# A two-layer hybrid recurrent decoder step on one core: another order in the chunk recurrence, and state additions that read 128 rows

**Profile.** One profiled execution on the slowest core, in us unless ns is written; L12 is line 12 of the kernel. 1 busy time (PEld: TensorE's weight loads), 2 busy tenths in 40 slices (PEclk: granted clock), 3 DMA queues, 4 the chain that ended last, 5 costly groups with the idle time before them and its releaser, 6 DMA issues. The chain is left out here.

```text
span 1938.6 us, 35765 instructions
## 1 busy us (share of the span) xinstructions
PE 1758.2 (91%) x13446; PEld 1676.0 (86%) x13446; DVE 974.0 (50%) x2136; ACT 835.7 (43%) x1860; POOL 97.2 (5%) x165
## 2 busy tenths in 40 slices
PE   5999977887899999999889998788689999999995
PEld 4999967775699999999889997687559999999995
DVE  5275256656554444444354823666655544445444
ACT  5235545556243333333342355455544433333333
POOL 0020110003000000000002011000110000000000
PEclk8999999997799999999989999999769999999997
DMA  4321000003366333322042210000217733323211
GB/s 161 104 83 57 22 5 1 1 1 75 120 106 129 87 87 87 106 78 71 9 147 78 82 44 4 1 1 1 50 26 175 120 96 87 87 88 108 77 32 47
DMA packets 128707, 132.81 MB, mean 69 GB/s; under 512 B 32630, under 2 KB 95522, under 8 KB 128584
## 3 DMA queue, kind: packets, MB, share of 16 engines
q1 hardware_dynamic: 128584, 131.22, 25.5%
HBM read 121.53 MB, written 9.66 MB: 68 GB/s over the span
## 5 line engine op out<-in xcount | busy, mean ns | idle before, releaser
L308 PE MATMUL bank<-arena 128*128 128x272 f32 (+4 forms) x3488 | 1010.9, 290 | 26.5 <-DVE arena L352 13.2
L310 PE MATMUL bank<-arena 128*128 128x272 f32 (+4 forms) x3488 | 1008.2, 289 | 0.0
L309 PE MATMUL bank<-arena 128*128 128x272 f32 (+4 forms) x3488 | 1003.7, 288 | 0.0
L308 PEld LDWEIGHTS bank<-arena 128*128 128x128 f32 (+1 forms) x3488 | 652.1, 187 | 33.3 <-issue 16.5
L309 PEld LDWEIGHTS bank<-arena 128*128 128x128 f32 (+1 forms) x3488 | 653.2, 187 | 3.0 <-issue 2.1
L310 PEld LDWEIGHTS bank<-arena 128*128 128x128 f32 (+1 forms) x3488 | 653.0, 187 | 0.9
L352 DVE TENSOR_TENSOR arena<-sbuf,arena 128x512 fp32r<-128x512 f32 x296 | 200.9, 689 | 297.7 <-ACT arena L348 295.9
L348 ACT CAST arena<-sbuf 128x512 fp32r<-128x512 f32 x296 | 180.2, 619 | 325.9 <-PE bank L310 318.8
L3010 DVE TENSOR_TENSOR arena<-sbuf,arena 128x544 fp32r<-128x544 f32 x88 | 63.8, 725 | 141.7 <-ACT arena L2944 141.7
L2944 ACT CAST arena<-sbuf 128x544 fp32r<-128x544 f32 x88 | 57.0, 648 | 163.3 <-PE bank L310 158.3
L352 DVE TENSOR_TENSOR arena<-arena 128x512 fp32r<-128x512 f32 (+1 forms) x128 | 87.3, 702 | 77.8 <-ACT arena L348 77.3
(11 more groups left out here) (381 smaller groups left out, 1853.4 us busy)
## 6 DMA issues: line engine op xcount, KB each, us to landing
sbuf<-in_w_gate_up SPq DMA_DIRECT2D x176, 256.0 KB, 3.1
arena<-in_w_in SPq DMA_DIRECT2D x96, 256.0 KB, 2.8
sbuf<-in_w_down SPq DMA_DIRECT2D x88, 256.0 KB, 2.7
arena<-in_w_in SPq DMA_DIRECT2D x32, 260.0 KB, 2.7
sbuf<-in_w_out SPq DMA_DIRECT2D x32, 256.0 KB, 4.3
sbuf<-in_state_gdn_S SPq DMA_DIRECT2D x8, 512.0 KB, 6.0
out_s_S<-sbuf SPq DMA_DIRECT2D x8, 512.0 KB
arena<-in_x_prompt SPq DMA_DIRECT2D x4, 512.0 KB, 7.2
```

The costliest lines, as they stand in the source:

```text
L308: pe.matmul(out, wH, hH, start=first, stop=False)
L309: pe.matmul(out, wH, hL, start=False, stop=False)
L310: return pe.matmul(out, wL, hH, start=False, stop=last)
```

**Starting point.**

| | us |
|---|---|
| median of 3 runs | 1944.32 (1939.85 to 1944.51) |
| the profiled execution | 1940.42 |
| its span, first to last instruction | 1938.6 |
| TensorE busy | 1758.2 (91%) |
| VectorE busy | 974.0 (50%) |
| ScalarE busy | 835.7 (43%) |
| GpSimd busy | 97.2 (5%) |
| mean granted clock of TensorE | 0.945 |

**Computes.**

```python
# mLSTM, per chunk
m_new = mt[..., -1]
w_c = jnp.exp(bl + m - m_new)
ks = kc * jnp.exp(bl[..., None] - b + li - m_new[..., None])[..., None]
C_new = w_c[..., None, None] * C + jnp.einsum('bhsd,bhse->bhde', ks, vc)
# gated delta rule, per chunk
sol = lax.linalg.triangular_solve(a + eye, rhs, left_side=True, lower=True)
S_new = jnp.exp(dl)[..., None, None] * S + jnp.einsum(
    'bhsd,bhse->bhde', kc * jnp.exp(dl[..., None] - d)[..., None], u)
# HGRN2, per chunk
S_new = jnp.exp(bl)[..., None] * S + jnp.einsum('bhsc,bhse->bhce', kc * jnp.exp(bl[:, :, None] - bc), ic)
```

**Modification.** In the recurrence, on each engine's list:

- TensorE: `mix_turn(b - 1)` goes ahead of `hg_diagonal` and `inverse_start`. At the turn's end `hg_scores(c, 5)` and `key_products(c + 1)` go ahead of `ml_key_turn(b)`.
- ScalarE: the four exponentials of `ml_weights` become `ml_rises` and go behind the first product of level 3.
- VectorE: `m_next` goes from the end of `ml_differences` into `ml_decayed`, behind `ml_scores`. `hg_place(c, 4)` and `hg_operands(c, 6)` go ahead of `update(c, 6)`.

In the sampled stage the products of the additions read all 128 rows of keys and spread values. GpSimd clears `kdec` at the start, and `mks` and `hkdT` behind the spreading of the keys. `ux`, `hx` and `vx` move into memory of the arena where the recurrence had its own tiles, and `kqx`, `hqx`, `mqx` into the memory of the token projections.

```diff
@@ chunk_phase
+    m.top = m.arena + 3 * H * P
+    ux = m.take(nseq, H * DKG)
+    hx = m.take(H, nseq, DKH)
+    vx = m.take(H, nseq, DKM + 1)
...
-        kqx = m.take(H, nseq, 2, T)
-        hqx, mqx = m.take(2, nseq, 2, T), m.take(2, nseq, 2, T)
+        kqx = m.view(m.tokp_at + 2 * nseq * DKG, H, nseq, 2, T)
+        hqx, mqx = (m.view(m.tokp_at + i * nseq * P, 2, nseq, 2, T) for i in (4, 5))
         mnum, hnum = m.take(H, DKM + 1), m.take(H, DKH)
-        ux = m.take(nseq, H * DKG)
         end_w = m.take(2, nseq)
-
-        hx = m.view(m.tokp_at + 2 * nseq * DKG, H, nseq, DKH)
-        vx = m.view(m.tokp_at + 2 * nseq * DKG + H * nseq * DKH, H, nseq, DKM + 1)
...
@@ ScalarE
+            act.wait_ge(sig["keys_cleared"], 2)
             act.copy(hkdT[0:T, :], H1[0:T, 0:2 * P]).then_inc(sig["hg_kT"], 1)
@@ GpSimd
                 pool.memset(vS[:, :, 1], 0.0).then_inc(sig["v_padding"], 1)
+                pool.memset(kdec, 0.0).then_inc(sig["kdec_cleared"], 1)
                 pool.wait_ge(sig["padding"], 1)
...
                 x.then_inc(sig["gd_x"], 1)
+                for x in (mks, hkdT):
+                    pool.memset(x, 0.0).then_inc(sig["keys_cleared"], 1)
                 pool.wait_ge(sig["gd_x"], 1)
@@ VectorE
             dve.wait_ge(sig["gd_drows"], 1)
+            dve.wait_ge(sig["kdec_cleared"], 1)
...
                 dve.wait_ge(sig["ml_k_turned"], 1)
+                dve.wait_ge(sig["keys_cleared"], 2)
@@ TensorE
-                        mm = pe.matmul((M0, H1)[i % 2][half, 0:4 * n1], mks[0:T, j * P + 64 * odd:j * P + 64 * odd + 64],
-                                       vx[0:T, 2 * j + odd, 4 * q:4 * q + 4].rearrange("p b n -> p (b n)"),
+                        mm = pe.matmul((M0, H1)[i % 2][half, 0:4 * n1], mks[:, j * P + 64 * odd:j * P + 64 * odd + 64],
+                                       vx[:, 2 * j + odd, 4 * q:4 * q + 4].rearrange("p b n -> p (b n)"),
...
-                    pe.matmul((G3, G0, G1)[i % 3][:, :], kdec[0:T, h],
-                              ux[0:T, 4 * q:4 * q + 4, h * DKG:(h + 1) * DKG], start=True, stop=True
+                    pe.matmul((G3, G0, G1)[i % 3][:, :], kdec[:, h],
+                              ux[:, 4 * q:4 * q + 4, h * DKG:(h + 1) * DKG], start=True, stop=True
...
-                        mm = pe.matmul((H1, M0)[j][half, :], hkdT[0:T, j * P + 64 * odd:j * P + 64 * odd + 64],
-                                       hx[0:T, 2 * j + odd].rearrange("p b n -> p (b n)"), start=True, stop=True)
+                        mm = pe.matmul((H1, M0)[j][half, :], hkdT[:, j * P + 64 * odd:j * P + 64 * odd + 64],
+                                       hx[:, 2 * j + odd].rearrange("p b n -> p (b n)"), start=True, stop=True)
@@ recurrence_phase, TensorE
                     kS(b)
+                if i > 1:
+                    mix_turn(b - 1)
                 if now:
                     hg_diagonal(c)
                     inverse_start(c)
-                if i > 1:
-                    mix_turn(b - 1)
...
                     inverse_second(c, 6)
-                if old:
-                    ml_key_turn(b)
-                if now:
                     hg_scores(c, 5)
                     if c + 1 < CHUNKS:
                         key_products(c + 1)
                 if old:
+                    ml_key_turn(b)
                     ml_delta(b)
@@ recurrence_phase, ScalarE
                 act.activation(mW, mW, ACT.Exp).then_inc(sig["E"], 1)
+
+            def ml_rises(c):
+                act.wait_ge(*done("mW", c))
                 if c > 0:
                     act.wait_ge(*done("mqw", c - 1))
...
                     first_product(c, 3)
+                if old:
+                    ml_rises(b)
+                if now:
                     weighted_values(c)
@@ recurrence_phase, VectorE
-                dve.wait_ge(*done("wexp", c))
-                tt(mp.rearrange("p h b -> p (h b)"), cols[:, 1, c, 0:4], M[:, :, T - 1], ALU.add
-                   ).then_inc(sig["m_next"], 1)
...
                     dve.wait_ge(*done("num", c - 1))
+                tt(mp.rearrange("p h b -> p (h b)"), cols[:, 1, c, 0:4], M[:, :, T - 1], ALU.add
+                   ).then_inc(sig["m_next"], 1)
                 mul(mqw, m.mlF[:, 0:2, at(c)], wexp).then_inc(sig["mqw"], 1)
...
                 if now:
+                    hg_place(c, 4)
+                    hg_operands(c, 6)
                     update(c, 6)
                 if old:
                     ml_outputs(b)
-                if now:
-                    hg_place(c, 4)
-                    hg_operands(c, 6)
```

**Outcome.** The kernel now needs 2.3% less time.

| | before | after |
|---|---|---|
| median of 4 runs, us | 1944.41 (1939.85 to 1945.2) | 1899.49 (1898.81 to 1900.75) |
| the profiled execution | 1940.42 | 1899.84 |
| its span | 1938.6 | 1898.0 |
| TensorE busy | 1758.2 | 1734.0 |
| mean granted clock | 0.945 | 0.959 |

The changed kernel takes 0.9774 of the time (0.9758 to 0.9791), 44.9 us less. The forecast was 1906, in a range of 1894 to 1924.

The account below looks back on a forecast made before the run. TensorE was taken to bound both stages, through waits and half-clock stretches. Savings of (10.8 + 7.4) x 2 = 36.4 us from the profiled 1940.4 gave 1904.0; the median was put at 1906, range 1894 to 1924.

Parts of the forecast that it names:

- The exponentials: Recurrence: moving four ScalarE exponentials behind level 3's copies saves 1.66 us at three chunks, 1.8 in the last: 6.8 a layer.
- VectorE's placing: Recurrence: level 4 placing and level 6 operands ahead of update 6 save 0.86 us at two turns, 1.7 a layer.
- Key products and mix turn: Recurrence: key products fill the key turn's wait, mix turn precedes the diagonal; 0.65 us at two turns, 1.3 a layer.
- The clock: Recurrence: fewer half-clock stretches as waits of 1.89 us go; 1.0 us a layer, bounds -3 to +5.
- The additions: Sampled stage: reading 128 rows raises the additions' clock from 0.50 to full, saving 8.2 us a layer, bounds 0 to 8.5.
- The clears: Sampled stage: three added GpSimd clears a layer cost 0.8 us, between 0 and 1.2, as VectorE stalls while GpSimd runs.
- The first rival: Sampled stage: the clock does not follow the rows, additions stay at 0.88 us a record; 1922 us, chance 0.14.
- the turns fall to half clock: Recurrence: new half-clock dips at three turns a layer, 1.8 us each, and gains lost; 1921 us, chance 0.17.
- A hidden wait in the place of the exponentials: Recurrence, level 3: another wait replaces the exponentials, giving back 5.0 us a layer; 1916 us, chance 0.07.
- any chunk's head slower: Recurrence: each chunk's head, diagonal to third product, stays at half clock; 1950 us and over, chance 0.02.
- The sum: Whole kernel: 10.8 us from the recurrence and 7.4 from the sampled stage, over two layers, 36.4 us saved.

Follow-up runs that it names:

- exps_only: The before kernel with only ScalarE's four exponentials and VectorE's m_next moved: 1924.58 us.
- after_mix_back: The after kernel with the mix turn put back behind the diagonal and the inverse's start: 1899.84 us.
- after_key_turn_back: The after kernel with the key turn put back ahead of the last scores and the key products: 1901.96 us.
- rows64: The after kernel with the sampled stage's additions reading 64 rows, not 128, clears kept: 1909.78 us.
- rows96: The after kernel with the sampled stage's additions reading 96 rows, not 128, clears kept: 1897.59 us.
- rows32_clears: The after kernel with the sampled stage's additions reading 32 rows again, clears kept: 1911.27 us.

**Why the prediction was right, point by point.**

**The exponentials (6.8 us a layer).** The timeline of level 3, chunk 2, of after:

```profile
349.69 0.63 ACT L2315 ACTIVATE arena<-arena 128x512 f32<-128x512 f32 x1 [1.19 <-DVE arena L2479]
...
350.48 0.38 ACT L2256 COPY arena<-bank 128x256 f32<-128x256 f32 x1
350.74 1.25 ACT L2324 ACTIVATE arena<-arena,sbuf 64x128 f32<-64x128 f32 x3
...
350.90 1.16 PE L2023 MATMUL bank<-arena 128*128 128x128 f32 x8 [0.18 <-ACT arena L2256]
```

From the end of E to the second product it took 2.29 us and takes 0.58: 1.71 less, where 1.66 was taken. It came at all three chunks. In the last chunk L2070's wait fell from 1.9 to 0.21 us, as forecast:

```profile
420.40 0.38 PE L2070 MATMUL bank<-sbuf,arena 1*128 1x1 f32 x4 [0.21 <-DVE arena L2482]
```

**VectorE's placing (1.7).** At the turn into chunk 1: 6.91 to 6.09 us, 0.82 where 0.86 was taken. The drain (from the last second product of level 6 to the sampled stage) went from 32.6 to 29.7, 2.9 where this and the exponentials made 0.86 + 1.8 = 2.7. Both drains hold some half clock, so the 2.9 is not order alone.

**Key products and mix turn (1.3).** The turn from chunk 1 to 2 of after:

```profile
330.39 1.99 PE L1972 MATMUL bank<-sbuf 128*128 128x256 f32 x8
332.22 0.38 PE L1954 MATMUL bank<-sbuf 128*128 128x128 f32 x2
333.12 0.71 PE L2098 MATMUL bank<-arena 128*128 128x130 f32 x4 [0.52 <-DVE arena L2482]
...
336.55 0.66 PE L2130 MATMUL bank<-sbuf,arena 128*128 128x128 f32 x4 [1.37 <-ACT arena L2374]
...
338.12 1.13 PE L1988 MATMUL bank<-arena,sbuf 128*128 128x256 f32 x4 [0.48 <-ACT arena L2270]
```

The key turn no longer waits. The gain is not at the diagonal, as the prediction said: 9.44 us from the last second product before, 9.43 now, with ScalarE's query copies (L2270) last in both. The mix turn waits for ScalarE's outputs but holds nothing up. Behind the diagonal 2.85 became 2.25: 0.6 where 0.65 was taken. The two kernels with one reordering taken back split this otherwise: 0.47 for the mix turn and 0.4 for the key products, so the two do not simply add. Turn into chunk 1, exponentials at three chunks, two mix turns and drain make 0.8 + 5.1 + 1.2 + 2.9 = 10.0 us a layer, against 9.8 predicted.

**The clock (1.0), the term that was mis-sized.** The recurrence gave 12.0 and 16.9 us, so the clock gave about 2 and 7, and 9 us in the two layers where 2 were taken. The prediction counted three stretches at half clock a layer, each behind a wait of 1.89 us, as layer 1 of before has them. Layer 2 of before has five: two at turns, one in the drain, and two behind the wait for the exponentials at level 3. The move of the exponentials takes the stretches at level 3 away together with the waits. From the start of the second product of level 3 to that of level 6, in layer 2 of before and in layer 1 of exps_only:

```profile
1302.74:1320.12 17.38, 17.08 (x136) 16.75 (x137) 8.99 (x26) 8.71 (x37) 0.00 (x0) 0.90 0.00 1
353.76:369.51 15.75, 15.45 (x137) 15.12 (x137) 8.51 (x24) 10.07 (x41) 0.00 (x0) 1.00 0.00 1
```

That is 1.6 us for each such stretch. exps_only and after have none there.

At the turns, I had taken the gain low because idle time would gather before the diagonal and might bring new slow stretches. It did gather there, but split by the mix turn into 1.37 and 0.48 us [the rows above]. Of the eight kernels with the whole order, 12 of 16 layers took 172.1 us; the other four took 173.6 to 173.8, each with half clock at one of its two turns with a mix turn (in after, the turn into chunk 3 of layer 1). after_mix_back and after_key_turn_back leave one long wait at the turn (2.95 and 1.89 us), and all four of their layers have half clock at one of the two turns, which costs 1.4 and about 1.7 us. The price of the waits of 1.89 us should have been counted over both layers, and the bounds of -3 to +5 were too narrow above: layer 2 won 7. What the clock decides at is not shown: the same wait in the same kernel had a slow stretch behind it at one turn and none at the next. That two shorter waits bring fewer than one long one is what these turns have in common (4 of 32 turns against 4 of 8); it was not varied by itself. That the time came out only 6.5 us under the forecast is in part luck: the clock and the sampled stage brought 9.5 us more than was taken, and the untouched stages gave back 5.6.

**The additions (8.2).** TensorE's timeline of after, and the last addition on VectorE:

```profile
469.20 1.10 PE L1787 MATMUL bank<-arena 128*64 128x260 f32 x8
...
471.77 6.50 PE L1804 MATMUL bank<-arena 128*128 128x512 f32 x14
478.56 1.10 PE L1804 MATMUL bank<-arena 128*128 128x512 f32 x2 [0.29 <-DVE sbuf L1298]
479.59 1.94 PE L1813 MATMUL bank<-arena 128*64 128x512 f32 x8
481.64 0.69 DVE L1298 TENSOR_TENSOR sbuf<-sbuf,bank 128x512 f32<-128x512 f32 x1 [0.17 <-PE bank L1813]
```

L1808's four products took 3.68 us and take 1.94. From the first record of the large additions to the end of VectorE's last it was 501.00 - 482.57 = 18.4 us and is 482.33 - 471.77 = 10.6: 7.9 won. The series of VectorE was put at 9.9; that it is the later engine now is seen in its 8.90 busy us of 9.68, and in the 0.29 us that TensorE waits for it ahead of the last two records. Another 0.8 to 0.9 us came ahead, in the mLSTM additions (L1787), which the sum had left out: they took 3.5 and 3.4 us to the next group and take 2.6. So 8.7 in all.

The first rival, that the clock does not follow the rows, fell with rows64 and rows96. The Trainium skill ("TensorE: Matmul & The Clock Gate", Part 1) ties the full clock to sustained activity and does not speak of rows; here the gapless 17.56 us over 64 rows at 0.50 speak against activity alone, whatever its rows. Its table ("Why this matters for your kernels") says that a product over 32 rows takes as long as one over 128. This case's traces agree at equal clock: the mLSTM additions took 2.58 us to the next group with 32 rows in layer 1 of rows32_clears, where the clock was still 1.00, and 2.57 with 128 in after. So reading more rows cost nothing.

**The clears (0.8).** Their own lengths were estimated well, 0.54 and 2 x 0.34 us:

```profile
435.74 0.52 POOL L1236 MEMSET arena<- 128x512 f32 x1
447.94 0.55 POOL L1268 MEMSET arena<- 128x256 f32 x2
444.28 3.79 DVE L1301 TENSOR_TENSOR arena<-arena 64x64 f32<-64x64 f32 x6
448.00 0.27 DVE L1301 TENSOR_TENSOR arena<-bank,sbuf 32x128 f32<-32x128 f32 x1
```

The 0.8 us that they were to hold VectorE or TensorE up did not come. The prediction carried the 0.63 us a product over from GpSimd's spreading to its clears: beside the spreading a product of 64x64 takes that long, and without it 0.22 us (five in 1.09 at 451.64). But VectorE's product beside the two later clears took 0.27 us, as it did before without a clear beside it (at 458.47), and rows32_clears has them at no visible cost. That product reads a bank and one SBUF tile; one with two SBUF tiles did not stand beside a clear. The lower bound, 0, was right.

**The other rivals.** That the turns fall to half clock came true at one turn in the two layers of after and cost about 1.5 us there, not at three turns a layer. A hidden wait in the place of the exponentials did not come, since L2023 waits 0.18 us; nor was any chunk's head slower. **The sum** of 36.4 us against 40.6 in the profiled executions: the clock was put 7 us too low, the sampled stage 2.5 too low (8.4 + 8.9 = 17.3 us for the two layers against 14.8), and against that stand the 5.6 us by which the untouched stages were longer in this execution.

**What to carry to other kernels.**

Split busy time from idle time stage by stage before and after: what busy time loses at the same instruction count is clock, and here it was about a third of what the reordering won. A busy stretch at half clock with products over few rows is worth trying with all 128 rows and zeros in the keys, since the wider read cost nothing here at equal clock. At a turn where one wait can't be shortened, put independent work into it rather than behind it (0.47 us a turn here, and fewer turns at half clock), and look which engine's chain ends last before counting a removed wait as won.

**What of the hardware was not expected.**

Products that followed one another without a gap stayed at 0.50 for 17.6 us over 32 and over 64 rows and ran at 1.00 in 9.7 us over 96 and 128, with the same columns and the same order, also where rows 32 to 127 of the large products were zero on both sides. The clock had been 1.00 just before and fell although TensorE was busy for 12.05 of the 12.50 us before. And identical waits had different consequences: 1.89 us was followed by a clock of 0.86 over 12 us at one turn and 1.00 at the next, and the unchanged recurrence of after took 173.6 and 172.1 us in its two layers in one execution, 172.1 and 173.6 in the other.
